# Expert down weights asked for by the scalar engine on its own DMA queue

### What does this kernel compute?

```python
hid = jax.nn.silu(xblk @ w_gate[e]) * (xblk @ w_up[e])   # 1024 -> 512
return hid @ w_down[e]                                   # 512 -> 1024
...
y = jnp.sum(yb[dest].reshape(M, TOP_K, D_) * gates[..., None], axis=1)   # TOP_K = 2
x = x + y
```

### Which lines change?

The requests for the down weights of experts 3 to 63 leave SP's program. ScalarE makes them, on its own DMA queue, behind its copy of the gates in each step: in the step of e it asks for down(e+2). It makes no wait of its own for the buffer, since `finish(e)` ahead of it has waited until down(e-1) was multiplied, which is the last use of that buffer. The last down matrix is still asked for in two halves. Gate and up weights stay on SP's queue in their order.

```diff
-        def load_down(e, used, b):
-            sp.wait_ge(Q["down_done"], used)
-            sp.dma_start(w_down[b], into(e, "exp_w_down_2").rearrange("a (p j) n -> p (a j) n", p=P)).then_inc(down_in[b], 16)
...
                     load_gate(k * NBUF + 4 + i, k * NBUF + 2 + i, (4 + i) % NBUF)
                     load_up(k * NBUF + 4 + i, k * NBUF + 2 + i, (4 + i) % NBUF)
-                    load_down(k * NBUF + 3 + i, k * NBUF + 1 + i, (3 + i) % NBUF)
...
             load_gate(NE - 1, NE - 3, (NE - 1) % NBUF)
-            load_down(NE - 2, NE - 4, (NE - 2) % NBUF)
             load_up(NE - 1, NE - 3, (NE - 1) % NBUF)
-            sp.wait_ge(Q["down_done"], NE - 3)
-            src, b = into(NE - 1, "exp_w_down_2").rearrange("a (p j) n -> p (a j) n", p=P), (NE - 1) % NBUF
-            sp.dma_start(w_down[b][:, 0:2], src[:, 0:2]).then_inc(down_in[b], 16)
-            sp.dma_start(w_down[b][:, 2:4], src[:, 2:4]).then_inc(mem["lone_in"], 16)
...
             act.wait_ge(Q["sgt_made"], e + 1)
             nc.scalar.copy(sgt[b].rearrange("p m t -> p (m t)"), B[6][:, 0:T]).then_inc(Q["sgt_ready"], 1)
+            if tail and not (isinstance(e, int) and e + 2 >= NE - 1):
+                refill_down(e + 2, (b + 2) % NBUF)
+            elif isinstance(e, int) and e + 2 == NE - 1:
+                refill_last_down()
...
+        def refill_down(e, b):
+            act.dma_start(w_down[b], down_weights(e)).then_inc(down_in[b], 16)
+
+        def refill_last_down():
+            src, b = down_weights(NE - 1), (NE - 1) % NBUF
+            act.dma_start(w_down[b][:, 0:2], src[:, 0:2]).then_inc(down_in[b], 16)
+            act.dma_start(w_down[b][:, 2:4], src[:, 2:4]).then_inc(mem["lone_in"], 16)
```

More of the change, by code:

```diff
@@ L2361, in rest_of_pass @@
                 load_up(e, e - 2, e % NBUF)
-                load_down(e - 1, e - 3, (e - 1) % NBUF)
             with sp.Fori(1, ROUNDS - 1) as k:
@@ L2455, in take_sorted, with down_weights @@
                 nc.scalar.copy(x_sorted[:, 2 * (at + i):2 * (at + i) + 2, half * T:(half + 1) * T], view(B[4 + i][:, :], 2, T)).then_inc(Q["sorted_taken"], 1)
+        def down_weights(e):
+            w = a["exp_w_down_2"]
+            w = w[0, e:e + 1] if isinstance(e, int) else w[0, bass.ds(e, 1)]
+            return w.rearrange("a (p j) n -> p (a j) n", p=P)
         def finish(e):
```

### Where does the old version spend its time?

How to read it: one execution, slowest core, us unless ns; L and a number is a source line. 1 busy time by engine, 2 the same in 40 slices (tenths; PEclk the granted TensorE clock), 3 DMA queues, 4 the chain that set the end, 5 groups by cost and what they waited for, 6 DMA issues and landing times.

```text
span 1417.1 us, 34632 instructions
## 1 busy us (share of the span) xinstructions
PE 1071.3 (76%) x15426; PEld 768.9 (54%) x15426; DVE 341.8 (24%) x971; ACT 218.0 (15%) x598; POOL 65.3 (5%) x116
## 2 busy tenths in 40 slices
PE   7999999999998989866656566566556656566565
PEld 4776587645886677644444444444444444444443
DVE  2564156411673451111101011110111111011111
ACT  1172117300442111100000000000000000000000
POOL 1100010000111100000000000000000000000000
PEclk9999999999999999988998988888898988888888
DMA  8742245134130799999999999999999999999997
GB/s 299 265 176 73 92 154 203 31 129 127 60 121 4 300 380 428 429 431 433 430 431 433 431 431 431 433 430 431 433 431 431 432 432 430 432 432 431 431 431 322
DMA packets 69472, 463.37 MB, mean 327 GB/s; under 512 B 14853, under 2 KB 18342, under 8 KB 44454
## 3 DMA queue, kind: packets, MB, share of 16 engines
q1 hardware_dynamic: 65232, 459.77, 78.2%
q10 hardware_dynamic: 4182, 2.74, 0.7%
HBM read 461.45 MB, written 1.05 MB: 326 GB/s over the span
## 4 chain that ended last, share of the span: by engine, by line
DMA 54%; PE 21%; issue 1%; DVE 1%; ACT 0%; POOL 0%; SPq 0%; POOLq 0%; DVEq 0%
DMA weight_slots<-in_exp_w_down_dram 54%; PE bank L2547 5%; PE bank L1463 3%; PE bank L2532 2%; PE bank L1478 1%; PE bank L2524 1%; PE bank L1458 1%; PE bank L1912 1%; PE bank L1699 1%; PE bank L2564 1%; PE bank L1680 0%; PE bank L1557 0%; PE bank L1687 0%; PE bank L2510 0%; PE bank L1634 0%
## 5 line engine op out<-in xcount | busy, mean ns | idle before, releaser
L2532 PE MATMUL bank<-weight_slots,work_region 128*32 128x128 f32 x5120 | 184.8, 305 | 119.5 <-DMA weight_slots<-in_exp_w_up_dram 97.4
L2532 PEld LDWEIGHTS bank<-weight_slots,work_region 128*32 128x32 f32 x5120 | 159.2, 123 | 146.5 <-DMA weight_slots<-in_exp_w_up_dram 107.6
L2547 PE MATMUL bank<-weight_slots,work_region 128*32 128x256 f32 x1376 | 115.7, 488 | 90.0 <-DMA weight_slots<-in_exp_w_down_dram 86.2
L2532 PE MATMUL bank<-work_region 128*32 128x128 f32 x2560 | 91.4, 303 | 59.2 <-DMA work_region<-in_exp_w_up_dram 51.5
L2547 PEld LDWEIGHTS bank<-weight_slots,work_region 128*32 128x32 f32 x1376 | 59.1, 133 | 132.4 <-issue 95.6
L2532 PEld LDWEIGHTS bank<-work_region 128*32 128x32 f32 x2560 | 78.7, 122 | 72.3 <-DMA work_region<-in_exp_w_up_dram 56.6
L2459 ACT COPY work_region<-bank 128x256 f32<-128x256 f32 x64 | 23.8, 372 | 596.7 <-PE bank L2547 596.7
L2735 DVE TENSOR_SCALAR work_region<-work_region 128x128 f32<-128x128 f32 x128 | 38.5, 343 | 277.3 <-PE bank L2555 277.3
L2746 DVE TENSOR_TENSOR work_region<-work_region,bank 128x128 f32<-128x128 f32 x64 | 23.9, 373 | 285.9 <-PE bank L2532 285.9
L549 PE MATMUL bank<-weight_slots,normed_features 128*128 128x512 f32 (+2 forms) x272 | 92.7, 497 | 0.0
L2547 PE MATMUL bank<-work_region 128*32 128x256 f32 x672 | 55.4, 482 | 42.8 <-DMA work_region<-in_exp_w_down_dram 41.8
(11 more groups left out here) (442 smaller groups left out, 1212.2 us busy)
## 6 DMA issues: line engine op xcount, KB each, us to landing
weight_slots<-in_exp_w_up_dram SPq DMA_DIRECT2D x42, 2048.0 KB, 40.7
weight_slots<-in_exp_w_down_dram SPq DMA_DIRECT2D x42, 2048.0 KB, 40.4
weight_slots<-in_exp_w_gate_dram SPq DMA_DIRECT2D x41, 2048.0 KB, 41.4
work_region<-in_exp_w_gate_dram SPq DMA_DIRECT2D x22, 2048.0 KB, 41.4
work_region<-in_exp_w_up_dram SPq DMA_DIRECT2D x21, 2048.0 KB, 40.6
work_region<-in_exp_w_down_dram SPq DMA_DIRECT2D x21, 2048.0 KB, 40.4
weight_slots<-in_w_in_dram SPq DMA_DIRECT2D x15, 2048.0 KB, 9.8
weight_slots<-in_w_out_dram SPq DMA_DIRECT2D x6, 2048.0 KB, 7.8
```

Source lines behind the costliest of these rows:

```text
L2532: mm = nc.tensor.matmul(B[bank][BLK * j:BLK * (j + 1), 0:P], x[:, c], w[:, c, j * P:(j + 1) * P], start=c == 0, stop=c == KC - 1, tile_pos ...
L2547: mm = nc.tensor.matmul(B[7][BLK * j:BLK * (j + 1), 0:256], hidt[u][:, BLK * k:BLK * (k + 1)], w_down[u][:, k, j * 256:(j + 1) * 256], sta ...
```

### How fast was the old version?

| what | value |
|---|---|
| median of 3 runs | 1421.09 us (1419.5 to 1424.58) |
| the profiled execution: its own time, its span | 1418.81 us, 1417.1 us |
| TensorE matmul busy | 1071.3 us (76%) |
| VectorE, ScalarE, GpSimd busy | 341.8, 218.0, 65.3 us |
| mean granted TensorE clock | 0.914 of full speed |
| DMA | 463.37 MB, mean 327 GB/s over the span |
| the chain that ended last | 54% waits for down weights, 21% TensorE |
| an expert's transfer | 2048 KB, 40 to 41 us from request to landing |

### What was expected?

Bound by transfers at 431 GB/s, with the last landing staying at about 1409 us. TensorE's 17.8 us less 9.7 end 8.1 us behind it, against 1.11 before: plus 7 us, so 1428 us, range 1417 to 1435.

### Did it help?

The kernel needs nearly the same time, 0.27% more.

The change made the kernel slightly slower: 1424.57 us (median of 12 runs, 1421.52 to 1428.13) against 1420.05 us for the kernel before (12 runs, 1418.95 to 1424.58). The ratio is 1.0027 with a 95% interval of 1.0018 to 1.0037, so plus 2.6 to 5.3 us. The profiled execution took 1423.35 us, with a span of 1421.6 us.

The account below looks back on a forecast made before the run.

Parts of the forecast that it names:

- The direction: Whole kernel: slower, by plus 7 us, to 1428 us.
- the place: End of the expert stage: work behind the last landing grows from 1.11 to 8.1 us, while the middle keeps its rate.
- the change of order: End of the expert stage: the last up matrix lands last, not half of a down matrix, at about 1409 us.
- a TensorE that is late at the end: Last experts: TensorE still owes 17.8 us from expert 62's up landing, ending 8.1 us behind the last landing; plus 7 us.
- the loss that was thought likely, over 0.3%: Whole kernel: slower by more than 0.3%, chance 0.58.
- the middle keeps its rate: Mid-stage: the same bytes move, no blocked request is set free, and the DMA engines stay at 431 GB/s.
- down weights run ahead: Expert stage: two queues share the engines about equally, so down weights, a third of the bytes, land early.
- 17.8 us of TensorE's work: From the up landing of expert 62: up, down, combine, gate, down, combine, up, VectorE's part and down, summed.
- the 5.4 us that were counted: Behind the last up landing: up 2.31, VectorE's part 0.37 and down 2.69 us.
- The lower sum given beside the forecast: End, if TensorE is not late: 2.31 + 0.37 + 2.69 - 1.11 = plus 4.3 us.
- The rival of no change: Expert stage: transfers served in order of asking whatever the queue, down still lands last, 1421 us; within 0.3% had chance 0.28.

### Why the prediction missed the size: the order of the last landings costs, but less than forecast

The forecast was 1428 us (1417 to 1435), 7 us slower; the kernel became 3.8 us slower by the ratio, 1.0027 (1.0018 to 1.0037), at 1424.57 us. The direction, the place and the change of order held. One step of the mechanism failed, a TensorE that is late at the end, and with it the forecast size was almost twice what was measured; the loss that was thought likely, over 0.3%, is not shown.

**The main cause.** On its own queue the last down matrix (expert 63) no longer stands behind the gate and up matrices that were asked for earlier. In the kernel after it moved beside them: gate landed at 1402.6 us, the first half of down at 1403.9, up at 1410.0, the second half of down at 1410.2. TensorE needs that half only after up and VectorE's part, not before 1412.9 us, so the last thing it waits for is the up matrix of expert 63 and no longer half of that down matrix. Then up, VectorE's part and a whole down product follow the wait, 4.84 us, where half a down product, 1.11 us, did: plus 3.73 us. With this one request alone on the second queue the kernel took 1424.5 us (ratio 1.0032); with it alone put back on the synchronous engine's it took 1420.3 us (ratio 1.0011, interval 0.9999 to 1.0023) and half a down product was again all that followed the last landing. With all on one queue and the last two requests exchanged, so that the up matrix lands last without a second queue, it took 1426.16 us (ratio 1.0042); there a lower clock behind the wait added to the loss.

**Right: the middle keeps its rate.** The DMA engines move 431 GB/s before and after. From the first request that waits in the expert stage to the last landing it took 891.69 us before, 891.30 after, 890.85 with the last request put back, 891.22 with only the last request moved, and 891.36 with one queue and the last two requests exchanged. Neither the second queue nor ScalarE's later requests cost anything that these traces show. The Trainium skill ("DMA: Bandwidth & Descriptors", Issuing engines are not separate DMA queues) says that requests from several engines run on the same 16 DMA engines and save only issue time. On the rate the trace agrees, 431 GB/s either way.

**Right in the middle: down weights run ahead.** It was supposed that two queues with work share the engines about equally. In the middle they do; transfers by queue in the kernel after (packets, MB, share; q1 is the synchronous engine's, q10 ScalarE's), 1106 to 1109 us:

```profile
q10 hardware_dynamic: 42, 0.69, 53.5%
q1 hardware_dynamic: 44, 0.62, 48.5%
```

A down matrix lands in 14.2 us and TensorE no longer waits for it. That bought nothing, since the idle time moved to the gate and up products. The last one did not run ahead: its second half landed behind the last up matrix.

**Wrong: TensorE late at the end.** The step that failed put the landing of the up matrix of expert 62 at 9.7 us before the last one, as if only one gate and one up matrix were still to move. From there it added 17.8 us of TensorE's work and found TensorE late, for plus 7 us. In the trace of the kernel after (timeline of TensorE: start us, length us; idle time in brackets) it was not late:

```profile
1391.90 0.35 ACTq L2462 DMA_DIRECT2D weight_slots<-in_exp_w_down_dram  x1
...
1395.40 1.95 PE L2536 MATMUL bank<-work_region 128*32 128x128 f32 x64 [0.38 <-DMA work_region<-in_exp_w_up_dram]
...
1402.70 2.70 PE L2536 MATMUL bank<-weight_slots,work_region 128*32 128x128 f32 x64 [1.99 <-DMA weight_slots<-in_exp_w_gate_dram]
...
1408.56 1.15 PE L2568 MATMUL bank<-work_region 32*128 32x256 f32 x16
1410.01 1.96 PE L2536 MATMUL bank<-weight_slots,work_region 128*32 128x128 f32 x64 [0.31 <-DMA weight_slots<-in_exp_w_up_dram]
```

The last down matrix was asked for only at 1391.9 us, so three matrices moved after the up matrix of expert 62 and not two. That up matrix was multiplied from 1395.40 us on, 14.6 us before the last one, which is three transfers of 4.87 us (2.10 MB at 431 GB/s). With 14.6 in the place of 9.7 the same 17.8 us end 3.2 us behind the last landing, less than the 5.4 us that were counted for the work that must follow it: TensorE not late. In the trace the last combine was over at 1409.7 us, 0.3 us ahead of the last landing; that is a narrow margin. The lower sum given beside the forecast, plus 4.3 us for a TensorE that is not late, was the one that applied. Of it, up and down were sized by means over the whole stage, 2.31 and 2.69 us; in the tail, at a granted clock of 1.00, they took 2.00 and 1.98. VectorE's part took 0.87 and not 0.37, as the transpose behind the product (0.32) and the hand-overs had been left out. That gives 3.74, the measured 3.73 within rounding.

**The rival of no change**, transfers served in the order of asking, fell: a down matrix took 14.2 us to land where one on the shared queue had taken 40.4. With only the last down matrix on the second queue, its halves, asked for from 1378.8 us on, landed at 1390.6 and 1398.4 us, before the last gate matrix, which was asked for at 1353.8 and landed at 1399.8.

### What carries over to other kernels?

Here the transfers already filled the DMA engines, and a second queue changed no rate (431 GB/s before and after), only the order of landing. In such a case ask which transfer lands last with the new order, and how much work is chained behind it. A request that stood last for a reason, because the least work follows it, loses that place on a queue of its own; here moving it alone gave a loss as large as that of the whole change (ratio 1.0032 against 1.0027). When the end is estimated, list what is still to move at that moment, request by request, before adding up the compute.

### What did the runs show of the hardware that was not expected?

Two queues with work moved equal numbers of packets, not of bytes. The last down matrix is asked for in two halves, whose packets are smaller: about 8 KB each in the lines below, where those of a whole down matrix had 16 KB (0.69 MB in 42 packets). From 1396 to 1400 us, in the kernel after (packets, MB, share; q1 is the synchronous engine's queue, q10 ScalarE's):

```profile
q1 hardware_dynamic: 74, 1.06, 62.2%
q10 hardware_dynamic: 75, 0.61, 36.9%
```

The halves get 0.61 of 1.67 MB, where whole matrices got about half. Asked for late and served at this rate, the second half landed only at 1410.2 us (asked for at 1392.3, landed 17.9 us later), just behind the last up matrix. The Trainium skill ("DMA: Bandwidth & Descriptors", Queues, rings and completion order) says that each DMA engine goes round the queues that have work, one packet from each; the trace agrees.

The granted clock of TensorE in the stretch from 1000 to 1200 us was 0.79 with the down weights on the second queue, against 0.85 before. The up and gate matmuls grew from 184.8 to 215.0 us in their largest group, while the down products shrank from 115.7 to 93.8 us in theirs. The stage took no longer for it (891.30 against 891.69 us), since TensorE waits for weights there; why the clock differs is open. At the end the clock does count: with one queue and the up matrix asked for last, TensorE idled for 6 us, the clock was then granted at 0.50 (1.2 GHz), and the 4 us of up and down took 7.4; in the kernel after, TensorE had worked until 0.3 us before the last landing, and they ran at the full 2.4 GHz, as this window shows (columns as in the window at the top):

```profile
1410.00:1417.00 7.00, 5.04 (x112) 3.34 (x112) 1.70 (x6) 0.86 (x3) 0.00 (x0) 1.00 0.01 2
```
